# The newest tap of the RG-LRU's short convolution, for the core's own tokens, on ScalarE instead of TensorE

## The chip, the cores and the metric

One Trainium2 chip, all eight NeuronCores. A sequence of 2048 tokens is cut in two halves of 1024, one core each, and there are four sequences: core `2b+h` computes half `h` of sequence `b`. No data passes between cores. A core holds SBUF (128 partitions) and eight PSUM banks of 2 KB per partition. TensorE (PE), VectorE (DVE), ScalarE (ACT) and GpSimd (POOL) each work through their own instruction list in order and meet only at semaphores. The metric is the device time in microseconds of the slowest core.

## The reference, cut to what matters

```python
z = rms_norm(h) @ w_in + b_in
x_lru, g_lru, u_conf, g_conf = split(z)            # 1024, 1024, 2048, 1024 columns
xc = causal_depthwise_conv(x_lru, lru_conv_w, lru_conv_b)   # 4 taps: y[t] = b + sum_k w[k] * x[t-3+k]
r = sigmoid(xc @ w_gate_a + b_gate_a); i = sigmoid(xc @ w_gate_x + b_gate_x)
a = exp(-8 * r * softplus(-lam)); u = sqrt(1 - a*a) * i * xc
y_lru = associative_scan(a, u) * silu(g_lru)
y_conf = conformer_conv(u_conf, ...) * silu(g_conf)         # 31 taps, LayerNorm, pointwise
h = h + rms_norm(concat(y_lru, y_conf) @ w_out)
```

Tap `k = 3` is the newest: it multiplies the token itself.

## The kernel before, in words

Each core computes its own 1024 tokens ("own") and, for the recurrence's state, also the 1040 tokens before them ("prefix": 1024 and 16 meta tokens). Channels lie on partitions and tokens run along the free dimension. The program has four parts: RMS norm, transposes and the Conformer's GLU projections (to 175 us); the main loop over eight channel blocks `j` of 128 channels (175 to 388 us); the SiLU projections, LayerNorm and pointwise product (to 483 us); the output projection with the last norm (to 594 us). All orders are written out by hand, one instruction list per engine.

A turn of the main loop works on the prefix of block `j` and on the own tokens of block `j-1`. Its list on TensorE is: `xp(j,0)` (16 matmuls of a projection, 348 tokens), `conv4(True, j-1, 0)` and `conv4(True, j-1, 1)` (the own short convolution, two halves of 512 tokens), `xp(j,1)`, `gates(True, j-1, 0)` (one matmul for each of the gates r and i), `xp(j,2)`, `gates(True, j-1, 1)`, `gate_g(j,0)`, `conv31(2j)`, `gate_g(j,1)`, two prefix convolutions, and then the own projection `xo` in four pieces of 8 matmuls, with the third prefix convolution and the prefix gates between them, and `conv31(2j+1)`.

`conv4` (L503 and on) is a depthwise convolution done as a matrix product: four matmuls that accumulate in one PSUM bank, each with a diagonal 128x128 weight `dg4[:, 4j+k, :]` and the input `XL` shifted by `k`. `XL[j % 2]` (bf16) holds the projected prefix and own tokens of a block; `evac_xo` (L1094, two halves, semaphore `v_xo`) writes its own part. `evac_xc` (L1105, DVE) takes the finished convolution out of PSUM, adds the bias `lcb`, writes `XO` in f32 (`xmo` in the trace; the prefix has `XP`, `xmp`) and raises `v_xc`. POOL then casts it to bf16 (`cast_xc`, L1329, `xcbo`, semaphore `p_xcb`), and TensorE's `gates` (L526 and L530) read that. ScalarE takes the gates out of PSUM with tanh (`gate_r` L805, `gate_i` L813), DVE multiplies (`gate_in` L1113), and `decay` (L822, L823), `mult` (L828), `inject` (L1120) and the scans (L1125, L1140) follow. `XO` is reused: `decay` writes the squared decay over it, and `inject` (semaphore `v_u`) reads it last.

The convolutions and gates share the three PSUM banks 3, 4 and 7 in rotation (`CHAIN`): one may start when what lay in the bank three places earlier has been taken out. So the second own r gate waits for `evac_xc` of the second half, and the second own i gate for the tanh of the first own r gate. ScalarE's list at the seam of two turns is `gate_r` and `gate_i` of the prefix's last third, then `csq(2j+1)` (L840, the square of the Conformer sums), `decay(False, j)`, and the own gates of block `j`. DVE's list there is `evac_xo(j,0)`, `scan_o(j-1)`, `gate_in(False,j,0)`, `evac_xo(j,1)`, two `gate_in`, `evac_c(2j+1)` (L1171), `evac_xp(j+1,0)` (L1083), and the two own `evac_xc`. Block 7's own part comes after the loop, between the first SiLU projections.

Of the kernel before, what the change touches and what calls it, by code (L numbers as in the profile page):

```python
# [9 lines left out]
ALU = mybir.AluOpType  # L10
AF = mybir.ActivationFunctionType
# [4 lines left out]
TP = 1040  # L16
TO = 1024
EPS = 1e-6
KT = 16
NWIN = 6  # L20
NQ = 8
PT = [(0, 348), (348, 346), (694, 346)]
OT = [(0, 512), (512, 512)]
# [9 lines left out]
    "p_iota p_xcb "  # L33
    "v_set v_sd v_rs v_hb v_tr v_v v_vh v_vfix v_xp v_xfix v_xc v_i v_u v_hin v_hst v_scan v_yl v_c "
    "v_mu v_msq v_var v_sub v_cn v_pw v_tot v_sd2 v_rs2 v_res v_blank v_xlz a_trh v_trh "
    "a_lam a_sq a_sd a_tr a_ub a_ubh a_r a_i a_m2 a_a a_m a_g a_gc a_c2 a_ln a_rstd a_s "
    "a_osq a_sd2 "
    "t_tr t_ub t_ua t_ubh t_uah t_xp t_xo t_g t_gc t_cv t_ga t_gx t_c31 t_sq t_pw t_op"
).split()
# [44 lines left out]
def chain_bank(kind, own, j, t):  # L84
    return (3, 4, 7)[CHAIN.index((kind, own, j, t)) % 3]
# [58 lines left out]
def build_program():  # L144
# [24 lines left out]

    VC = {}  # L170
    c = 0
    for nm, w in (("b_in", 40), ("lcb", 8), ("bga", 8), ("bgx", 8), ("lam", 8), ("pwb", 8),
                  ("cdbP", 64), ("lnwP", 64), ("lnbP", 64)):
        VC[nm] = c
        c += w
# [8 lines left out]
    with stack:  # L184
        S = Sems()
# [64 lines left out]
        XL = [place("xl%d" % i, (2080,), BF16) for i in range(2)]  # L250
# [3 lines left out]
        XP = place("xmp", (TP,), F32)  # L254
# [3 lines left out]
        XO = place("xmo", (TO,), F32)  # L258
# [22 lines left out]
        PSB = [nc.alloc_psum_tensor("ps%d" % b, [128, 512], F32).ap() for b in range(8)]  # L281
# [46 lines left out]
        def _(e):  # L328
# [91 lines left out]
            for b in range(4):  # L420
                e.matmul(PSB[b], lhsT=row1[0:1, :], rhs=NROW[0:1, 512 * b:512 * b + 512], start=True,
                         stop=True).then_inc(S.t_np, 1)
# [80 lines left out]
            def conv4(own, j, t):  # L503
                t0, n = (OT if own else PT)[t]
                o = TP + t0 if own else t0
                sem, v = chain_free(S, "cv", own, j, t)
                e.wait_ge(sem, v)
                if own:
                    e.wait_ge(S.v_xo, 2 * j + 2)
                else:  # L510
                    e.wait_ge(S.v_xp, 3 * j + t + 1)
                    if t == 2:
                        e.wait_ge(S.v_xfix, j + 1)
                b = PSB[chain_bank("cv", own, j, t)]
                for k in range(4):
                    ins = e.matmul(b[:, 0:n], lhsT=dg4[:, j * 4 + k, :], rhs=XL[j % 2][:, o + k:o + k + n],  # L516
                                   start=(k == 0), stop=(k == 3))
                ins.then_inc(S.t_cv, 1)

            def gates(own, j, t):  # L520
# [165 lines left out]
        def _(e):  # L686
# [121 lines left out]
            def gate_i(own, j, t):  # L808
                t0, n = (OT if own else PT)[t]
                if own and t == 0 and j > 0:  # L810
                    e.wait_ge(S.v_yl, j)
                e.wait_ge(S.t_gx, chain_n(own, j, t))
                e.activation(out=(IO if own else IP)[:, t0:t0 + n], in_=PSB[chain_bank("i", own, j, t)][:, 0:n],  # L813
                             func=AF.Tanh, bias=vcol("hgx", j), scale=0.5).then_inc(S.a_i, 1)
# [20 lines left out]
            def csq(g4):  # L835
# [3 lines left out]
                    e.wait_ge(S.v_sum, 2 * (g4 - 2) + 2)  # L839
                e.activation(out=CSQ[g4 % 2], in_=C[:, 4 * g4:4 * g4 + 4, :], func=AF.Square).then_inc(S.a_c2, 1)  # L840

            e.wait_ge(S.v_set, 12)
            e.wait_ge(S.v_hb, 17)
            for j in range(8):
                if j > 0:
                    csq(2 * j - 1)
                    decay(False, j - 1)
                    gate_r(True, j - 1, 0)
                    gate_i(True, j - 1, 0)
                    gate_r(True, j - 1, 1)  # L850
                    gate_i(True, j - 1, 1)
                    decay(True, j - 1)
                csq(2 * j)
                if j > 0:
                    mult(False, j - 1)
                    mult(True, j - 1)
                silu_g(j, 0)
                silu_g(j, 1)
                gate_r(False, j, 0)
                gate_i(False, j, 0)  # L860
                gate_r(False, j, 1)
                gate_i(False, j, 1)
                gate_r(False, j, 2)
                gate_i(False, j, 2)

            def silu_gc(m):
                j, h = m // 2, m % 2
# [50 lines left out]
        def _(e):  # L918
# [179 lines left out]
            def evac_xc(own, j, t):  # L1098
                t0, n = (OT if own else PT)[t]
                e.wait_ge(S.t_cv, chain_n(own, j, t))  # L1100
                if own and t == 0 and j > 0:
                    e.wait_ge(S.v_u, 2 * j)
                if not own and t == 0 and j > 0:
                    e.wait_ge(S.v_u, 2 * j - 1)
                e.tensor_scalar(out=(XO if own else XP)[:, t0:t0 + n], in0=PSB[chain_bank("cv", own, j, t)][:, 0:n],  # L1105
                                scalar1=vcol("lcb", j), scalar2=None, op0=ALU.add).then_inc(S.v_xc, 1)

            def gate_in(own, j, t):
# [358 lines left out]
def _layout(inp):  # L1467
# [6 lines left out]
    def cols(v, n):  # L1474
        return np.asarray(v, f).reshape(n, 128).T
# [22 lines left out]
    for c in range(16):  # L1498
# [4 lines left out]
    vec = np.zeros((128, 512), f)  # L1503
    c = 0
    parts = [cols(inp["b_in"][0], 40), cols(inp["lru_conv_b"][0], 8), cols(inp["b_gate_a"][0], 8),
             cols(inp["b_gate_x"][0], 8), cols(inp["lru_lambda"][0], 8), cols(inp["conf_pw_b"][0], 8),
             phases(inp["conf_dw_b"][0]), phases(inp["conf_ln_w"][0]), phases(inp["conf_ln_b"][0])]
    for p_ in parts:
        vec[:, c:c + p_.shape[1]] = p_
# [40 lines left out]
```

## Time and profile before

| | us |
|---|---|
| median of 3 runs | 606.13 |
| the three runs | 605.23, 606.13, 716.21 |
| the profiled execution (device time) | 603.0 |
| its span, slowest core (core 1) | 601.5 |
| spans of the eight cores | 596.6 to 601.5 |
| busy: PE, DVE, ACT, POOL | 578.8, 340.1, 295.8, 85.6 |
| granted TensorE clock, core 1 | 0.995 of full speed |

The span runs from the first to the last instruction of a core; 1.5 us of the profiled execution's 603.0 lie around it. Matmuls are pipelined: a record's duration (379 ns for 512 columns) overlaps with the next record, so the chain of waits, which counts each stretch once, is the view for what a matmul costs on the way to the end.

### The profile page before, as it was taken

Reading aid. Unit: us, or ns where it says so; the run is one execution under the profiler, and the core shown is the slowest. Engines: PE = TensorE matmul, PEld = TensorE weight load, DVE = VectorE, ACT = ScalarE, POOL = GpSimd, SP = SyncE. Lnnn points to the kernel's source line nnn. Section 1 sums busy time; section 2 is a strip of 40 time slices with the busy share of each in tenths; the row PEclk is TensorE's granted clock in tenths of the full one; section 3 lists DMA queues with packets and bytes.
Section 4 is the critical chain, followed back from the end, with each engine's and each line's share of the span. In section 5 each row is a group of like instructions: output and inputs, shape, how many; then the busy total and the mean of one; then the engine's idle time right before and its main releaser. Section 6 shows DMA issues by size and latency. Waiting matters only on the chain.

```text
span 601.5 us, 11064 instructions; the slowest of 8 cores (596.6 to 601.5 us)
## 1 busy us (share of the span) xinstructions
PE 578.8 (96%) x3898; PEld 328.1 (55%) x3898; DVE 340.1 (57%) x502; ACT 295.8 (49%) x451; POOL 85.6 (14%) x129
## 2 busy tenths in 40 slices
PE   7679999999999999999999999999999999999994
PEld 2467866666655555555555655544554444444442
DVE  5355546551124587877787787839727605444433
ACT  2449576651224657576757666627994004212211
POOL 1002001001002041322313131522210000000000
PEclk9989999999999999999999999999999999999999
DMA  8998999964998454544444444299999303434441
GB/s 183 229 239 246 226 232 245 232 124 78 173 175 145 79 105 79 93 81 80 79 80 80 80 80 80 42 154 176 174 174 201 135 1 139 141 139 147 171 172 72
DMA packets 30407, 83.57 MB, mean 139 GB/s; under 512 B 11249, under 2 KB 11377, under 8 KB 26993
## 3 DMA queue, kind: packets, MB, share of 16 engines
q0 software_dynamic: 11952, 43.52, 43.4%
q1 hardware_dynamic: 18402, 39.34, 20.8%
q8 instruction: 33, 0.54, 0.4%
q14 instruction: 20, 0.16, 0.1%
HBM read 115.82 MB, written 10.55 MB: 210 GB/s over the span
## 4 chain that ended last, share of the span: by engine, by line
PE 90%; DMA 7%; DVE 1%; issue 1%; ACT 0%; DVEq 0%; SPq 0%; ACTq 0%
PE ps L353 53%; PE ps L662 18%; DMA xs<-xo 7%; PE ps L516 5%; PE ps L653 5%; PE ps L543 3%; PE ps L338 2%; PE ps L530 1%; PE ps L526 1%; PE ps L612 1%; PE ps L600 1%; DVE hnb L956 0%; PE ps L553 0%; DVE outt L1295 0%; ACT jk L692 0%
## 5 line engine op out<-in xcount | busy, mean ns | idle before, releaser
L353 PE MATMUL ps<-hnt,win 128*128 128x512 bf16 (+3 forms) x1584 | 265.0, 323 | 8.3 <-ACT hnt L705 3.2
L353 PEld LDWEIGHTS ps<-hnt,win 128*128 128x128 bf16 x1584 | 136.6, 98 | 115.0 <-issue 9.8
L911 ACT ACTIVATE jk<-ps 128x512 bf16<-128x512 f32 x32 | 19.1, 597 | 107.8 <-PE ps L662 107.6
L353 PE MATMUL ps<-hntp,win 128*128 128x346 bf16 (+2 forms) x480 | 63.0, 283 | 0.1
L662 PE MATMUL ps<-wout,yl 128*128 128x512 bf16 x256 | 60.0, 379 | 0.0
L662 PE MATMUL ps<-wout,yc 128*128 128x512 bf16 x256 | 60.0, 379 | 0.0
L353 PEld LDWEIGHTS ps<-hntp,win 128*128 128x128 bf16 x480 | 40.0, 97 | 20.3 <-issue 0.2
L1289 DVE TENSOR_TENSOR outt<-ps,npost 128x512 f32<-128x512 f32 x32 | 22.0, 690 | 45.3 <-ACT jk L911 45.2
L692 ACT ACTIVATE jk<-xs 128x2048 bf16<-128x2048 f32 (+1 forms) x17 | 32.4, 1909 | 28.2 <-DMA xs<-xo 20.5
L1321 POOL DMA_DIRECT2D win<-w_in_r x36 | 19.1, 532 | 189.3 <-PE ps L353 113.6
L662 PEld LDWEIGHTS ps<-wout,yc 128*128 128x128 bf16 x256 | 25.1, 98 | 30.2
L662 PEld LDWEIGHTS ps<-wout,yl 128*128 128x128 bf16 x256 | 25.0, 98 | 30.2
L956 DVE SCALAR_TENSOR_TENSOR hnb<-xs,vecs,npre 128x2048 bf16<-128x2048 f32 (+1 forms) x17 | 40.0, 2350 | 1.8
L1329 POOL CAST xcbp<-xmp 128x346 bf16<-128x346 f32 (+1 forms) x24 | 30.9, 1289 | 23.7 <-DVE xmp L1105 23.6
L516 PE MATMUL ps<-xl,dg__60 128*128 128x512 bf16 (+2 forms) x160 | 31.9, 338 | 0.0
L353 PE MATMUL ps<-hnt,wine 128*128 128x352 bf16 x192 | 29.5, 312 | 0.0
L840 ACT ACTIVATE csq<-c 128x512 f32<-128x512 f32 x16 | 10.1, 632 | 39.3 <-DVE c L1171 39.2
L805 ACT ACTIVATE rp<-ps,vecs 128x346 f32<-128x346 f32 (+1 forms) x24 | 13.2, 552 | 30.1 <-DVE vecs L1134 16.2
L653 PE MATMUL ps<-st,pw 128*128 128x512 bf16 x128 | 27.8, 379 | 0.0
L887 ACT ACTIVATE sprime<-c,vecs 128x128 bf16<-128x128 f32 x64 | 25.5, 482 | 2.2 <-DVE c L1235 2.2
L983 DVE SCALAR_TENSOR_TENSOR v<-ps,vecs,sg 128x352 bf16<-128x352 f32 x15 | 8.7, 581 | 27.6 <-PE ps L353 27.6
L1083 DVE TENSOR_SCALAR xl<-ps,vecs 128x346 bf16<-128x346 f32 (+1 forms) x24 | 13.9, 580 | 17.6 <-PE ps L353 17.6
(135 smaller groups left out, 715.7 us busy)
## 6 DMA issues: line engine op xcount, KB each, us to landing
win<-w_in_r POOLq DMA_DIRECT2D x36, 512.0 KB, 8.0
dg<-taps POOLq DMA_DIRECT2D x16, 640.0 KB, 8.2
xs<-xo SPq DMA_DIRECT2D x8, 1024.0 KB, 12.4
xs<-xp SPq DMA_DIRECT2D x8, 1024.0 KB, 14.8
wout<-w_out POOLq DMA_DIRECT2D x16, 512.0 KB, 16.0
xe<-xo SPq DMA_DIRECT2D x8, 1024.0 KB, 5.2
out<-outt SPq DMA_DIRECT2D x32, 256.0 KB, 2.1
vd<-v SPq DMA_DIRECT2D x8, 264.0 KB, 9.4
```

The lines of the kernel that those rows point to most:

```text
L353: ins = e.matmul(out, lhsT=WIN[win_slot(q)][:, k, :], rhs=rhs(k), start=(k == 0), stop=(k == KT - 1))
L516: ins = e.matmul(b[:, 0:n], lhsT=dg4[:, j * 4 + k, :], rhs=XL[j % 2][:, o + k:o + k + n], start=(k == 0), stop=(k == 3))
L543: ins = e.matmul(PSB[5][:, 128 * i:128 * i + 128], lhsT=DG[g4 % 2][:, 40 * i + 8 * m:40 * i + 8 * m + 8, :].rearrange("p a b -> p (a b)"), ...
L653: ins = e.matmul(PSB[PW_BANK[m % 8]], lhsT=PW[ci][:, co * 128:(co + 1) * 128], rhs=ST[:, ci, 4 * hh:4 * hh + 4, :].rearrange("p a b -> p ( ...
L662: return e.matmul(PSB[(i % 2) * 4 + dsl], lhsT=y[:, cc % 8, i * 128:(i + 1) * 128], rhs=WOUT[cc][:, dsl * 512:(dsl + 1) * 512], start=(cc ...
L692: e.activation(out=JK[0:n, :], in_=XS[i % 4][0:n, :], func=AF.Square, accum_out=SQ[i]).then_inc(S.a_sq, 1)
L887: e.activation(out=SP_[:, g, :], in_=C[:, g, :], func=AF.Silu, bias=vcol("lnbP", g), scale=vcol("lnwP", g)).then_inc(S.a_s, 1)
L911: e.activation(out=JK2, in_=PSB[(i % 2) * 4 + dsl], func=AF.Square, accum_out=OSQ[i][:, dsl:dsl + 1]).then_inc(S.a_osq, 1)
L956: e.scalar_tensor_tensor(out=HNB[i % 3][0:n, :], in0=XS[i % 4][0:n, :], scalar=RS[i], in1=NPRE[0:n, :], op0=ALU.mult, op1=ALU.mult).then_i ...
L1289: e.tensor_tensor(out=OUTT[i % 2][:, sl], in0=PSB[(i % 2) * 4 + dsl], in1=NPOST[:, sl], op=ALU.mult).then_inc(S.v_on, 1)
L1321: e.dma_start(out=WIN[win_slot(q)], in_=win_d[WIN_COL[q]]).then_inc(d_win[win_slot(q)], 16)
L1329: e.tensor_copy(out=(XCBO if own else XCBP)[:, t0:t0 + n], in_=(XO if own else XP)[:, t0:t0 + n]).then_inc(S.p_xcb, 1)
```

## The change

For the own tokens `conv4` issues three of its four matmuls (`OWN_PE_TAPS = 3`, taps 0 to 2). The newest tap and the bias are computed by ScalarE: `last_tap(j)`, one activation (Identity) of 128x1024 with scale `tap[4j+3]` and bias `lcb[j]`, reads `XL` and writes `XO` in f32. It stands behind `gate_i(False, j, 2)`, ahead of `csq(2j+1)`, and waits for `v_xo` (both halves of the own projection in `XL`) and for `v_u` of the block before. `evac_xc` of the own tokens, which was a TENSOR_SCALAR (PSUM plus bias), is now a TENSOR_TENSOR: it waits for `a_tap` and adds the PSUM bank to `XO` in place. The weights stand in 32 more columns of `vecs`, which its load at the start brings in. The prefix keeps four taps on TensorE.

```diff
+OWN_PE_TAPS = 3
...
-    for nm, w in (("b_in", 40), ("lcb", 8), ("bga", 8), ("bgx", 8), ("lam", 8), ("pwb", 8),
+    for nm, w in (("b_in", 40), ("lcb", 8), ("bga", 8), ("bgx", 8), ("lam", 8), ("pwb", 8), ("tap", 32),
...
-                for k in range(4):
+                nk = OWN_PE_TAPS if own else 4
+                for k in range(nk):
                     ins = e.matmul(b[:, 0:n], lhsT=dg4[:, j * 4 + k, :], rhs=XL[j % 2][:, o + k:o + k + n],
-                                   start=(k == 0), stop=(k == 3))
+                                   start=(k == 0), stop=(k == nk - 1))
...
+            def last_tap(j):
+
+                e.wait_ge(S.v_xo, 2 * j + 2)
+                if j > 0:
+                    e.wait_ge(S.v_u, 2 * j)
+                e.activation(out=XO, in_=XL[j % 2][:, TP + 3:TP + 3 + TO], func=AF.Identity, bias=vcol("lcb", j),
+                             scale=vcol("tap", 4 * j + 3)).then_inc(S.a_tap, 1)
...
                 gate_i(False, j, 2)
+                last_tap(j)
...
                 e.wait_ge(S.t_cv, chain_n(own, j, t))
-                if own and t == 0 and j > 0:
-                    e.wait_ge(S.v_u, 2 * j)
-                if not own and t == 0 and j > 0:
+                if own:
+                    e.wait_ge(S.a_tap, j + 1)
+                    e.tensor_tensor(out=XO[:, t0:t0 + n], in0=PSB[chain_bank("cv", own, j, t)][:, 0:n],
+                                    in1=XO[:, t0:t0 + n], op=ALU.add).then_inc(S.v_xc, 1)
+                    return
+                if t == 0 and j > 0:
                     e.wait_ge(S.v_u, 2 * j - 1)
-                e.tensor_scalar(out=(XO if own else XP)[:, t0:t0 + n], in0=PSB[chain_bank("cv", own, j, t)][:, 0:n],
+                e.tensor_scalar(out=XP[:, t0:t0 + n], in0=PSB[chain_bank("cv", own, j, t)][:, 0:n],
                                 scalar1=vcol("lcb", j), scalar2=None, op0=ALU.add).then_inc(S.v_xc, 1)
```

TensorE at the seam of two turns (here block 2's own convolution, inside turn 3), before:

```order
L543 MATMUL ps<-vp,dg_85 128x128 x20
L353 MATMUL ps<-hntp,win_66 128x348 x16
L516 MATMUL ps<-xl_87,dg__60 128x512 x8
L353 MATMUL ps<-hntp,win_66 128x346 x16
L526 MATMUL ps<-xcbo,wga 128x512
```

and after, the same place:

```order
L545 MATMUL ps<-vp,dg_85 128x128 x20
L354 MATMUL ps<-hntp,win_66 128x348 x16
L518 MATMUL ps<-xl_87,dg__60 128x512 x6
L354 MATMUL ps<-hntp,win_66 128x346 x16
L528 MATMUL ps<-xcbo,wga 128x512
```

The convolution has 6 matmuls where it had 8; nothing else moved on TensorE. ScalarE's list at that kind of seam, before:

```order
L813 ACTIVATE ip<-ps,vecs 128x346
L840 ACTIVATE csq_50<-c 128x512
L822 ACTIVATE xmp<-rp,vecs 128x1040
L823 ACTIVATE rp<-rp,vecs 128x1040
L805 ACTIVATE ro<-ps,vecs 128x512
```

and after:

```order
L815 ACTIVATE ip<-ps,vecs 128x346
L849 ACTIVATE xmo<-xl_87,vecs 128x1024
L842 ACTIVATE csq_50<-c 128x512
L824 ACTIVATE xmp<-rp,vecs 128x1040
L825 ACTIVATE rp<-rp,vecs 128x1040
L807 ACTIVATE ro<-ps,vecs 128x512
```

One activation of 1024 columns is new, ahead of `csq`, the two Exps and the first own r gate (`ro`).

## Rows read from the trace of the kernel before

**Rows 1.** The page: busy time by engine; the chain that ended last, by engine.
```profile
PE 578.8 (96%) x3898; PEld 328.1 (55%) x3898; DVE 340.1 (57%) x502; ACT 295.8 (49%) x451; POOL 85.6 (14%) x129
...
PE 90%; DMA 7%; DVE 1%; issue 1%; ACT 0%; DVEq 0%; SPq 0%; ACTq 0%
```
**Rows 2.** Stretches: us; busy PE, PEld, DVE, ACT, POOL; PE clock, DMA share, GB/s.
```profile
175.00:404.90 229.90, 229.90 (x1454) 127.76 (x1452) 165.31 (x226) 141.79 (x178) 61.65 (x79) 1.00 0.54 90
404.90:455.30 50.40, 50.40 (x330) 27.18 (x329) 29.77 (x36) 44.85 (x88) 8.97 (x17) 1.00 1.04 173
```
**Rows 3.** Chain of waits, block 2's own convolution: start us, us, what.
```profile
246.79 2.36 PE ps L353 x16
249.15 1.73 PE ps L516 x8
250.88 2.35 PE ps L353 x16
253.23 0.22 PE ps L526
```
**Rows 4.** Groups by line and shape: busy us, mean ns; idle before.
```profile
L1105 DVE TENSOR_SCALAR xmo<-ps,vecs 128x512 f32<-128x512 f32 x16 | 12.0, 751 | 2.8 <-PE ps L516 1.9
...
L1171 DVE TENSOR_TENSOR c<-ps,vecs 128x512 f32<-128x512 f32 x16 | 11.0, 690 | 10.5 <-PE ps L543 10.5
...
L823 ACT ACTIVATE ro<-ro,vecs 128x1024 f32<-128x1024 f32 x8 | 9.8, 1228 | 0.0
...
L828 ACT ACTIVATE xmo<-xmo,vecs 128x1024 f32<-128x1024 f32 x8 | 9.1, 1136 | 0.0
```
**Rows 5.** Timeline of ScalarE at that seam: start us, us, what, [idle before].
```profile
246.07 0.54 ACT L813 ACTIVATE ip<-ps,vecs 128x346 f32<-128x346 f32 x1
249.78 0.63 ACT L840 ACTIVATE csq<-c 128x512 f32<-128x512 f32 x1 [3.17 <-DVE c L1171]
250.42 1.28 ACT L822 ACT_TABLE_LOAD   x1
251.72 1.26 ACT L822 ACTIVATE xmp<-rp,vecs 128x1040 f32<-128x1040 f32 x1
252.88 1.24 ACT L823 ACTIVATE rp<-rp,vecs 128x1040 f32<-128x1040 f32 x1
254.03 0.67 ACT L805 ACTIVATE ro<-ps,vecs 128x512 f32<-128x512 f32 x1
```
**Rows 6.** Timeline of VectorE at the same seam.
```profile
247.41 0.79 DVE L1094 TENSOR_SCALAR xl<-ps,vecs 128x512 bf16<-128x512 f32 x1
...
249.54 0.57 DVE L1083 TENSOR_SCALAR xl<-ps,vecs 128x348 bf16<-128x348 f32 x1
250.19 1.55 DVE L1105 TENSOR_SCALAR xmo<-ps,vecs 128x512 f32<-128x512 f32 x2
253.34 0.58 DVE L1083 TENSOR_SCALAR xl<-ps,vecs 128x346 bf16<-128x346 f32 x1 [1.60 <-PE ps L353]
```
**Rows 7.** Timeline of TensorE's own gates after that seam.
```profile
253.06 0.38 PE L526 MATMUL ps<-xcbo,wga 128*128 128x512 bf16 x1
...
256.06 0.38 PE L530 MATMUL ps<-xcbo,wgx 128*128 128x512 bf16 x1
```
**Rows 8.** Timeline of GpSimd: the two own casts of block 2.
```profile
251.08 0.61 POOL L1329 CAST xcbo<-xmo 128x512 bf16<-128x512 f32 x1 [3.22 <-DVE xmo L1105]
251.87 0.61 POOL L1329 CAST xcbo<-xmo 128x512 bf16<-128x512 f32 x1 [0.18 <-DVE xmo L1105]
```
**Rows 9.** The same two engines later: block 7's second cast, and VectorE beside it.
```profile
394.79 0.94 POOL L1329 CAST xcbo<-xmo 128x512 bf16<-128x512 f32 x1 [0.18 <-DVE xmo L1105]
...
395.17 1.10 DVE L1162 TENSOR_TENSOR sums<-sums,csq 128x512 f32<-128x512 f32 x1
```
**Rows 10.** DMA: the load of vecs (issue to landing, us), and a stretch by busy time.
```profile
vecs<-vecs SPq DMA_DIRECT2D x1, 136.0 KB, 2.4
...
481.00:496.00 15.00, 15.00 (x71) 6.83 (x70) 1.50 (x2) 0.00 (x0) 0.00 (x0) 1.00 0.01 1
```

More of the change, by code:

```diff
@@ L35 @@
     "v_mu v_msq v_var v_sub v_cn v_pw v_tot v_sd2 v_rs2 v_res v_blank v_xlz a_trh v_trh "
-    "a_lam a_sq a_sd a_tr a_ub a_ubh a_r a_i a_m2 a_a a_m a_g a_gc a_c2 a_ln a_rstd a_s "
+    "a_tap a_lam a_sq a_sd a_tr a_ub a_ubh a_r a_i a_m2 a_a a_m a_g a_gc a_c2 a_ln a_rstd a_s "
     "a_osq a_sd2 "
@@ L1505, in _layout @@
     parts = [cols(inp["b_in"][0], 40), cols(inp["lru_conv_b"][0], 8), cols(inp["b_gate_a"][0], 8),
-             cols(inp["b_gate_x"][0], 8), cols(inp["lru_lambda"][0], 8), cols(inp["conf_pw_b"][0], 8),
+             cols(inp["b_gate_x"][0], 8), cols(inp["lru_lambda"][0], 8), cols(inp["conf_pw_b"][0], 8), lcw,
              phases(inp["conf_dw_b"][0]), phases(inp["conf_ln_w"][0]), phases(inp["conf_ln_b"][0])]
```

## The prediction

> **What bounds the kernel now.** I read four views in this order: the page, the busy time by stretch, the chain of waits, and the timelines of the four engines at one seam of the main loop. The page says that TensorE is busy 578.8 of 601.5 us, and that 90% of the chain that ended last runs on it [rows 1]. Busy time alone doesn't say that TensorE is never late, so the second view matters more: from 175.0 to 404.9 us, where all the touched instructions lie, TensorE is busy 229.90 of 229.90 us at a granted clock of 1.00, which is its 2.4 GHz level, and so it is from 404.9 to 455.3 us [rows 2]. In that stretch no matmul waits for anybody. VectorE is busy 165 us of the 230 there, ScalarE 142, POOL 62 [rows 2]. So what a matmul takes on TensorE is on the path, and what the other engines do is off it, as long as nothing comes later than TensorE asks for it.
>
> **What is removed.** Own convolutions stand in the chain as one piece of 8 matmuls of 512 columns in 1.73 us [rows 3], 0.216 us each, back to back with the projections on both sides. Two matmuls of every eight go, for eight blocks: 16 x 0.216 = 3.46 us. The weight loads overlap with matmuls, so I count nothing for them. Bounds of this term are tight: 3.4 to 3.5 us, because a matmul that streams 512 columns between others of its kind has no other price in the row.
>
> **What is added on ScalarE.** Eight activations of 128x1024 from SBUF to SBUF in f32. The trace has no Identity and none that reads bf16 `XL`. The nearest rows are the Exp with a scale and a bias taken from columns of `vecs`, 1.23 us, and the Sqrt with only a bias column, 1.14 us [rows 4]. `last_tap` has both columns, so I take 1.23 us, 9.8 us in all.
>
> Where does it lie? At block 2's seam `gate_i` ends at 246.61 and `csq` starts at 249.78 after 3.17 us of idle, waiting for VectorE [rows 5]. The new instruction is at the queue's head there and waits for the second half of `evac_xo`, which ends at 247.41 + 0.79 = 248.20 [rows 6]. It then runs to 249.43. Behind it are queued `csq`, the two Exps and the first own tanh. `csq` was going to start at 249.78, so 0.35 us are left and nothing moves. Its reader, `evac_xc`, starts at 250.19 in VectorE's order [rows 6], 0.76 us after the tap's end. So the wait for `a_tap` is already met. I cost ScalarE's part at nothing; the cover is those 3.17 us of idle time.
>
> If the cover is gone, the next thing to be late is a PE gate, by two ways. The first goes by VectorE and POOL: the first own cast ends at 251.08 + 0.61 = 251.69 [rows 8], and the first own gate stood at 253.06 [rows 7]. TensorE gets there 0.43 us sooner now (two matmuls), at 252.63, so 0.94 us are left. Together with the 0.76 us ahead of `evac_xc` the tap could end 1.70 us later than I say. The second goes by ScalarE itself: the second own i gate takes the bank that the first own tanh empties, which happens at 254.03 + 0.67 = 254.70 [rows 5], and TensorE wants it at 256.06 - 0.43 = 255.63 [rows 7]. That leaves 0.93 us, with the 0.35 us ahead of `csq` 1.28 us. This is the tighter one: **the tap may end 1.28 us late before TensorE waits at all.**
>
> The same seam comes for blocks 1 to 6. At block 7 there is more room, since no Exp follows it and VectorE waits for TensorE there. Block 0 has less work in front of it on VectorE.
>
> **What changes on VectorE and POOL.** Sixteen evacuations change from TENSOR_SCALAR at 751 ns to TENSOR_TENSOR from PSUM and SBUF. The nearest row is `evac_c`, of the same size and kind of operands, 690 ns [rows 4]. That is 0.06 us less each, about 1 us in all, off the path: VectorE sits idle 1.60 us soon after, until TensorE brings the next projection [rows 6]. The other end would be no gain at all. Either way zero.
>
> The first own cast on POOL runs beside the second evacuation. At block 7 a cast of the same size took 0.94 us instead of 0.61, beside two additions that read both operands from SBUF [rows 8, 9]. The new evacuation reads one operand from SBUF, the old one none. Bounds for the cast: nothing, or held until the second evacuation has ended, 0.6 us. Even that fits in the 0.94 us above, so I take nothing. The Trainium skill, "SBUF — State Buffer", § SBUF: two separate sides, says that VectorE and GpSimd exclude each other where VectorE's instruction has two SBUF inputs and GpSimd reads SBUF. By that rule the old and the new evacuation both leave the cast alone, which is the lower of my two bounds, and block 7's slow cast is what it forbids; the sum is the same by either.
>
> **The load at the start.** `vecs` grows from 136 KB to 152 KB. Its landing took 2.4 us [rows 10]; 16/136 of that, 0.28 us, is the upper bound, zero the lower. The first weights and token tiles queue behind it, where TensorE has to wait. I take 0.1 us.
>
> **The end.** Later loads are released by TensorE's progress and so move with it. The output weights are all in before they are needed: from 481 to 496 us, while the output projection has begun, the core moves 1 GB/s [rows 10], so no transfer is left there that the saved time could run into. The last norm after the last matmul is untouched.
>
> **Sum.** The profiled execution took 603.0 us, 1.5 us of it outside the span. 603.0 - 3.46 + 0.1 = 599.6 us, a difference of 3.4 us or 0.56%. The median of the runs shown is 606.13 us, 3.1 us above the profiled execution; with the same difference it comes to 606.13 - 3.4 = 602.7 us.
>
> **Rivals.**
>
> *ScalarE comes too late, and the kernel gets slower.* Place: `last_tap` at the seams of blocks 0 to 6. Mechanism: Identity doesn't share a function table with tanh, and a load of 1.28 us stands ahead of it, perhaps with another to get back. One load that could only start after the wait for `v_xo` moves the tap's end by 1.28 us, exactly the room, and costs nothing. Two cost the second one in full: 1.28 x 7 = 9.0 us, 599.6 + 9.0 = 608.6 us, on the runs' scale 611.7 us. It decides from 1.28 + 3.4/7 = 1.77 us of lateness on; below that the change still gains. For it: the trace doesn't show Identity. Against it: `csq` (Square) runs between tanh and the load for Exp without one of its own [rows 5], so simple functions seem to be at hand in the active set. The Trainium skill, "ScalarE: Activation LUTs", § Table sets: the hidden batching unit, says that identity is in every set, which speaks against this rival too. The same page (§ What ACT_TABLE_LOAD costs) prices a switch at about 2.66 us with a drain. The trace doesn't agree: the load starts at 250.42 and the Exp behind it at 251.72, 1.30 us [rows 5]. By the page's price one extra switch would already cost 1.38 us a seam, about 9.7 us. 6%.
>
> *Part of it is eaten.* The tap ends late by some tenths, because `evac_xo` ends later than at block 2, and a cast is held 0.6 us: together they exceed 0.94 us in some seams and TensorE waits. With a tap 1.2 us late and a cast 0.6 us late, 1.8 - 1.70 = 0.1 us a seam, under 1 us in all; with both 0.3 us worse, 0.4 us x 7 = 2.8 us. I put this case at 604.5 us on the runs' scale (about half of the gain). For it: VectorE is busy without a gap up to the seam. Against it: the rooms are several times the lateness that rows show. 9%.
>
> *The change brings nothing.* TensorE does 3.46 us less and the time is given back behind the loop, to a load or a chain that keeps its own pace. That gives 606.1 us. For it: the stretch from 404.9 to 455.3 us has the DMA at its fullest [rows 2]. Against it: TensorE waits for nothing there, and the loads are ready before the output projection needs them [rows 10]. 6%.
>
> **How the numbers follow.** The forecast has 78%, the rivals 6%, 9% and 6%, and 1% is left for what I don't see. The likeliest case gives 602.7 us. Its own spread is that of a median of few runs: the profiled execution was 3.1 us under the median, with 605.23 us between, so it may come out 2.5 us lower or 2 us higher. For 8 in 10 the range takes in the partly eaten gain and reaches to the case with no gain: 600.2 to 606.0 us. About 2% is what a measurement of this kernel can tell from no change, 12 us. No case is faster by that much: 1%. Only the slower rival with more than the two table loads would be slower by it: 2%. Within 2%: 97%.
>
> **What would show each step.** (1) The own convolution is a piece of 6 matmuls in 1.30 us in the chain of waits, and the main loop's stretch is 3.46 us shorter with TensorE still busy all of it. (2) The new activation takes 1.23 us and ends before VectorE's own `evac_xc` starts; the idle time before `csq` falls from 3.17 us to about 0.3 us; no table load is beside it. (3) The own `evac_xc` takes 690 ns, the casts stay at 0.61 us. (4) TensorE's first matmuls move by 0.1 us at most. The prediction is wrong if TensorE shows idle time at the own gates, if more table loads stand in ScalarE's list than before, or if the stretch from 405 us on is longer than it was.

## The result and the profile after

| | before | after |
|---|---|---|
| median | 606.64 us (4 runs) | 601.46 us (4 runs: 601.34 to 601.93) |
| ratio of the undisturbed runs | 1 | 0.9926, interval 0.9914 to 0.9938 |
| the same comparison repeated later (x4) | 1 | 0.9945, interval 0.9933 to 0.9957 |
| profiled execution: time, span of the slowest core | 603.0, 601.5 us | 601.4, 599.8 us |

One of the runs before, 716.21 us, was disturbed and is left out of the ratios. The kernel is faster by 0.55 to 0.74%, which is 3.3 to 4.5 us: clear of the noise here, and within the 2% that was called no change.

The page of the changed kernel:

```profile
PE 575.5 (96%) x3882; PEld 326.9 (54%) x3882; DVE 338.2 (56%) x502; ACT 304.9 (51%) x459; POOL 85.9 (14%) x129
...
PE 89%; DMA 7%; issue 1%; DVE 1%; ACT 0%; DVEq 0%; SPq 0%; ACTq 0%
```

Against [rows 1], TensorE has 16 matmuls less and 3.3 us less busy time, ScalarE eight instructions more and 9.1 us more, VectorE 1.9 us less. The main loop's stretch by busy time, to set against [rows 2]:

```profile
175.00:401.50 226.50, 226.38 (x1440) 126.17 (x1438) 163.43 (x226) 151.11 (x186) 61.80 (x79) 1.00 0.55 92
```

TensorE is busy 226.38 of 226.50 us. Almost all, but no longer all: 0.12 us are missing. They are what can be seen of one stall of 0.28 us; the record before it, which as always overlaps, hides the rest (x8, below). The chain of waits at block 2's seam, which answers to [rows 3]:

```profile
247.68 2.36 PE ps L354 x16
250.04 1.30 PE ps L518 x6
251.33 2.35 PE ps L354 x16
253.68 0.22 PE ps L528
```

The own convolution takes 1.30 us where it took 1.73, and nothing beside it has grown. Now ScalarE, VectorE, GpSimd and TensorE at that seam, for [rows 5 to 8]:

```profile
246.95 0.54 ACT L815 ACTIVATE ip<-ps,vecs 128x346 f32<-128x346 f32 x1
249.25 1.24 ACT L849 ACTIVATE xmo<-xl,vecs 128x1024 f32<-128x1024 bf16 x1 [1.75 <-DVE xl L1105]
250.67 0.63 ACT L842 ACTIVATE csq<-c 128x512 f32<-128x512 f32 x1 [0.17 <-DVE c L1185]
251.32 1.28 ACT L824 ACT_TABLE_LOAD   x1
...
254.92 0.67 ACT L807 ACTIVATE ro<-ps,vecs 128x512 f32<-128x512 f32 x1
```

```profile
248.30 0.80 DVE L1105 TENSOR_SCALAR xl<-ps,vecs 128x512 bf16<-128x512 f32 x1
...
250.43 0.57 DVE L1094 TENSOR_SCALAR xl<-ps,vecs 128x348 bf16<-128x348 f32 x1
250.92 1.28 DVE L1114 TENSOR_TENSOR xmo<-ps,xmo 128x512 f32<-128x512 f32 x2
253.79 0.58 DVE L1094 TENSOR_SCALAR xl<-ps,vecs 128x346 bf16<-128x346 f32 x1 [1.59 <-PE ps L354]
```

```profile
251.74 1.22 POOL L1343 CAST xcbo<-xmo 128x512 bf16<-128x512 f32 x2 [2.99 <-DVE xmo L1114]
```

```profile
253.52 0.38 PE L528 MATMUL ps<-xcbo,wga 128*128 128x512 bf16 x1
```

The new activation takes 1.24 us and ends at 250.49. `csq` waits only 0.17 us after it instead of 3.17 us, and for VectorE, not for the activation. No table load stands beside it. VectorE goes from `evac_xp` to the own evacuations without a gap, so `a_tap` is met when it is asked for. Both casts take 0.61 us.

Three segments cut from the chain of waits are used below. A: from the first prefix convolution to block 7's own one; seven own convolutions lie in it. B: from there to the last matmul, with one own convolution in it. C: from the last matmul to VectorE's end. They repeat within 0.15 us on all eight cores of a kernel, except A of x5 and x6 (0.2 us). What lies before A is the start, and that scatters by several us from core to core and from execution to execution: A begins between 174.6 and 179.4 us on the cores of the kernel before, and between 176.2 and 181.1 us on those of the changed kernel. The longer load of `vecs` is not needed for that difference: in x1, x9 and x11, which have the old `vecs`, A begins between 176.3 and 182.2 us. The table gives the slowest core.

| kernel | ratio (interval) | A us | B us | C us |
|---|---|---|---|---|
| before | 1 | 212.69 | 201.52 | 5.39 |
| changed | 0.9926 (0.9914 to 0.9938) | 209.92 | 201.09 | 5.04 |
| x1 TensorE's part alone | 0.9937 (0.9922 to 0.9953) | 209.64 | 201.10 | 5.39 |
| x2 ScalarE's part alone | 0.9996 (0.9987 to 1.0006) | 212.93 | 201.53 | 5.03 |
| x3 tap on VectorE | 0.9937 (0.9925 to 0.9949) | 210.08 | 201.05 | 5.03 |
| x4 changed, again | 0.9945 (0.9933 to 0.9957) | 209.95 | 201.05 | 5.02 |
| x5 activation twice | 0.9966 (0.9953 to 0.9979) | 211.38 | 201.09 | 5.05 |
| x6 activation three times | 1.0106 (1.0092 to 1.0120) | 219.29 | 201.09 | 5.05 |
| x7 two taps off | 0.9955 (0.9942 to 0.9969) | 211.40 | 200.62 | 5.03 |
| x8 changed, ScalarE's list shifted | one execution | 209.68 | 201.04 | 5.03 |
| x9 prefix tap off TensorE instead | 0.9997 (0.9988 to 1.0005) | 212.19 | 201.53 | 5.38 |
| x10 two taps off, other order | 0.9927 (0.9915 to 0.9938) | 209.44 | 200.67 | 5.03 |
| x11 before, VectorE's list shifted | one execution | 213.03 | 201.53 | 5.03 |

From before to after: A -2.77, B -0.43, C -0.35, together -3.55 us. The matmuls should give A -3.03 and B -0.43. So there are two things to explain, 0.27 us lost in A and 0.35 us won in C, besides the question of what hides the rest. In the two profiled executions the slowest core began A 1.76 us later after the change, which leaves 1.8 us of the 3.55 us: spans 601.5 and 599.8 us.

### The profile page after: what moved, and what is told of

It reads as the page before. It is cut to its first block, busy times and chain, and to the rows that moved or that the text cites. A ratio compares the mean times of both kernels' runs of the same rounds, so it can differ in the third digit from the quotient of the medians.

```text
span 599.8 us, 11064 instructions; the slowest of 8 cores (594.7 to 599.8 us)
## 1 busy us (share of the span) xinstructions
PE 575.5 (96%) x3882; PEld 326.9 (54%) x3882; DVE 338.2 (56%) x502; ACT 304.9 (51%) x459; POOL 85.9 (14%) x129
## 4 chain that ended last, share of the span: by engine, by line
PE 89%; DMA 7%; issue 1%; DVE 1%; ACT 0%; DVEq 0%; SPq 0%; ACTq 0%
PE ps L354 54%; PE ps L664 18%; DMA xs<-xo 7%; PE ps L655 5%; PE ps L518 4%; PE ps L545 3%; PE ps L339 2%; PE ps L532 1%; PE ps L528 1%; PE ps L614 1%; PE ps L602 1%; DVE hnb L967 0%; PE ps L555 0%; DVE outt L1309 0%; DVEq L185 0%
## 5 line engine op out<-in xcount | busy, mean ns | idle before, releaser
L518 PE MATMUL ps<-xl,dg__60 128*128 128x348 bf16 (+2 forms) x144 | 28.5, 333 | 0.0
L354 PEld LDWEIGHTS ps<-hnt,wine 128*128 128x128 bf16 x192 | 18.5, 98 | 9.3
```

The costliest lines, as they stand in the source:

```text
L354: ins = e.matmul(out, lhsT=WIN[win_slot(q)][:, k, :], rhs=rhs(k), start=(k == 0), stop=(k == KT - 1))
```

## The experiments

### x1 and x2: the two halves of the change apart

x1 is the kernel before with three own matmuls and nothing in place of the fourth, so that the newest own tap is missing:

```diff
-                for k in range(4):
+                nk = 3 if own else 4
+                for k in range(nk):
                     ins = e.matmul(b[:, 0:n], lhsT=dg4[:, j * 4 + k, :], rhs=XL[j % 2][:, o + k:o + k + n],
-                                   start=(k == 0), stop=(k == 3))
+                                   start=(k == 0), stop=(k == nk - 1))
```

> TensorE's part alone: the own convolution has three matmuls, nothing is added on ScalarE and the evacuation stays as it was, so the newest tap is missing from the own tokens' convolution. Theory A (only the 16 matmuls count): the main loop is 3.46 us shorter, the time 0.57% lower, ratio 0.994. Theory B (about 1 us of the 4.5 us comes from the ScalarE or VectorE side, such as the shorter evacuation): also 0.994 here, but clearly above the changed kernel's ratio of 0.9926. In the trace: TensorE without idle time in the main loop; the last norm shows which of the two lengths (201.5 or 201.9 us from the stats to the end) it has.

x2 is the changed kernel with all four matmuls back, so that the newest own tap counts twice:

```diff
-OWN_PE_TAPS = 3
+OWN_PE_TAPS = 4
```

> ScalarE's and VectorE's part alone: four matmuls stay on TensorE and the newest tap is added a second time, so the own convolution counts it twice. Theory A: nothing gained or lost on the path but 0.3 us at the start for the longer load of vecs: ratio 1.000 within 0.2%. Theory B: ratio 0.998, 1 us faster, because the gain beyond the matmuls sits here. The activation ends 0.7 us before VectorE wants it.

x1 gains 3.05 us in A and 0.42 us in B: 3.47 us, where 16 x 0.216 gives 3.46. Its ratio is 0.9937. x2 loses 0.24 us in A, wins 0.36 us in C, and its ratio is 0.9996: the eight activations, 9.9 us of ScalarE's time, and the new evacuations cost nothing that the runs can tell. So the gain is the matmuls' (theory A). Theory B wanted 1 us from ScalarE's or VectorE's side, and x2 doesn't have it. Both small differences, +0.27 in A and -0.35 in C, go with the other lists of ScalarE and VectorE, not with the matmuls. (The expectation for x1 names two lengths, 201.5 and 201.9 us; they were measured wrongly, and the pair that differs is C, 5.39 and 5.04 us.)

### x4: the changed kernel again

> The changed kernel once more, on the same chip and beside the same runs of the kernel before, so that the others can be set against it: ratio 0.9925 to 0.994. Theory A gives 0.9937 (3.46 + 0.35 us less in loop and last norm, 0.3 us more at the start) and puts the rest of the 4.5 us down to the start's scatter from execution to execution.

0.9945, just above the range of 0.9925 to 0.994 that I had expected. With the first comparison, 0.9926, the gain lies between 3.3 and 4.5 us. The steady part is -3.55 us, which is a ratio of 0.9941; it lies in the second interval, and the first one ends just below it, at 0.9938. A, B and C are the same as in the first profile within 0.03 us, so what differs between the two comparisons is the start. That it is the start's scatter is an inference from this; nothing was run to steady it.

### x5 and x6: how late may the tap be?

The activation is done twice (x5) or three times (x6) in a row, each behind the one before, and the evacuation waits for the last of them. x6, against the changed kernel:

```diff
-                e.activation(out=XO, in_=XL[j % 2][:, TP + 3:TP + 3 + TO], func=AF.Identity, bias=vcol("lcb", j),
-                             scale=vcol("tap", 4 * j + 3)).then_inc(S.a_tap, 1)
+                for rep in range(3):
+                    if rep:
+                        e.wait_ge(S.a_tap, 3 * j + rep)
+                    e.activation(out=XO, in_=XL[j % 2][:, TP + 3:TP + 3 + TO], func=AF.Identity,
+                                 bias=vcol("lcb", j), scale=vcol("tap", 4 * j + 3)).then_inc(S.a_tap, 1)
...
-                    e.wait_ge(S.a_tap, j + 1)
+                    e.wait_ge(S.a_tap, 3 * j + 3)
```

> The changed kernel with the new activation done twice in a row, so that it ends about 1.3 us later, just at the edge of the 1.28 us that I read as room. If the room is as read, VectorE waits about 0.6 us at the own evacuation, TensorE waits 0 to 0.2 us at each of the seven second own i gates, and the ratio is 0.994 to 0.997. If the tap's end were already on the path, every seam would be 1.3 us longer, 9 us in all, ratio 1.009. If there is far more room than read, no matmul waits at all.

> The new activation three times in a row, 2.6 us late, 1.3 us beyond the room. If the room is as read, TensorE shows a gap of about 1.3 us ahead of each of seven second own i gates, 9 us in all; less the gain of 3.8 us that makes the kernel 5 us slower than before, ratio 1.009. If the other way, by the evacuation and the cast (1.70 us of room), is what matters, the gap is 0.9 us and stands at the first own r gate, ratio 1.004. If ScalarE's delay can be caught up elsewhere, ratio under 1.000.

ScalarE, VectorE, GpSimd and TensorE of x6 at block 2's seam:

```profile
252.59 3.91 ACT L852 ACTIVATE xmo<-xl,vecs 128x1024 f32<-128x1024 bf16 x3 [1.75 <-DVE xl L1108]
256.40 0.61 ACT L842 ACTIVATE csq<-c 128x512 f32<-128x512 f32 x1
...
256.59 1.29 DVE L1117 TENSOR_TENSOR xmo<-ps,xmo 128x512 f32<-128x512 f32 x2 [2.25 <-ACT xmo L852]
...
257.42 0.61 POOL L1346 CAST xcbo<-xmo 128x512 bf16<-128x512 f32 x1 [5.33 <-DVE xmo L1117]
...
258.29 0.38 PE L528 MATMUL ps<-xcbo,wga 128*128 128x512 bf16 x1 [1.26 <-POOL xcbo L1346]
```

The whole chain can be read off: activation, evacuation, cast, gate, each waiting for the one ahead, and TensorE at the end with the first waits inside the loop: six of 1.25 to 1.27 us. Measured from the end of `evac_xo`, the tap ends 2.67 us later than in the changed kernel, and a turn is 1.59 us longer (first own r gates at 258.29 and 287.81, 29.52 us apart; 27.93 us in the changed kernel). In x5 it ends 1.34 us later and a turn takes 28.20 us (254.59 and 282.79), 0.27 us more. Both give the same room: 2.67 - 1.59 = 1.08 us and 1.34 - 0.27 = 1.07 us. I had read 1.28 us. The loss of a turn comes in two steps in x6, 1.42 us ahead of the first r gate (a record's last 0.16 us overlap with the next, so the profile names 1.26) and 0.16 us ahead of the second i gate. So the way by VectorE and the cast has 2.67 - 1.42 = 1.25 us of room, not 1.70, and ScalarE's own way, the tighter one as predicted, has 1.08. Most of what was missing in my sums is the handover between engines: 0.15 us from `evac_xo`'s end to the activation's start (249.10 to 249.25 in the changed kernel), and 0.26 us from the cast's end to the gate (258.03 to 258.29 here). That is 0.15 of the 0.20 us by which ScalarE's way was too wide, and 0.41 of the 0.45 us of the other.

A in x6 is 9.4 us longer than in the changed kernel: six turns of 1.59 us give 9.5. I had counted seven; at block 0's seam no first own gate waits.

### x3: the tap on VectorE

```diff
-                last_tap(j)
...
-                    e.wait_ge(S.a_tap, j + 1)
+                    e.wait_ge(S.v_tap, 2 * j + t + 1)
...
+            def tap_v(j, t):
+                t0, n = OT[t]
+                if t == 0 and j > 0:
+                    e.wait_ge(S.v_u, 2 * j)
+                e.wait_ge(S.v_xo, 2 * j + 2)
+                e.tensor_scalar(out=XO[:, t0:t0 + n], in0=XL[j % 2][:, TP + 3 + t0:TP + 3 + t0 + n],
+                                scalar1=vcol("tap", 4 * j + 3), scalar2=vcol("lcb", j), op0=ALU.mult,
+                                op1=ALU.add).then_inc(S.v_tap, 1)
...
+                if j > 0:
+                    tap_v(j - 1, 0)
+                    tap_v(j - 1, 1)
                 evac_xp(j, 0)
```

> The newest tap on VectorE instead of ScalarE, in two halves of 512 columns ahead of the evacuation. If VectorE's order has as much room at the seam as I read (0.94 us from the first own cast to the gate), two instructions of about 0.5 us each eat it just up, TensorE waits 0 to 0.2 us a seam and the ratio is 0.993 to 0.996. If it does not matter at all which engine takes the tap (the rule that multiplications belong on VectorE), the ratio equals the changed kernel's. If VectorE is the real limit of the main loop, the two halves push all that follows and the ratio is 1.00 or more.

```profile
251.38 0.99 DVE L1126 TENSOR_SCALAR xmo<-xl,vecs 128x512 f32<-128x512 bf16 x2
252.29 0.57 DVE L1093 TENSOR_SCALAR xl<-ps,vecs 128x348 bf16<-128x348 f32 x1
252.78 1.28 DVE L1113 TENSOR_TENSOR xmo<-ps,xmo 128x512 f32<-128x512 f32 x2
254.75 0.58 DVE L1093 TENSOR_SCALAR xl<-ps,vecs 128x346 bf16<-128x346 f32 x1 [0.69 <-PE ps L354]
```

VectorE does the tap in 0.99 us, ScalarE in 1.24. The Trainium skill, "ScalarE: Activation LUTs", § Rules for kernel authors, says to put multiplications and additions on VectorE, which per element is up to about three times as fast in bf16; the trace agrees as to which engine is faster, by 0.25 us in 1.24. In time it brings nothing: 0.9937, A 210.08 us. The 0.16 us more than with ScalarE are no price of the tap. In block 5 VectorE starts the prefix's `inject` 0.35 us late on all eight cores (it idles 2.20 us ahead of it, 1.85 us in the turn before), a delay of the kind that x8 and x11 are about; the other turns take 27.92 to 27.97 us, those of the changed kernel 27.92 to 27.94. Without its own late start each would have A at about 209.7 us (210.08 - 0.35, and 209.92 - 0.28 with ScalarE), an estimate. The tap takes 0.9 us of the 1.6 us that VectorE had free at the seam, and x7 shows what that room is good for.

### x8 and x11: an instruction that starts late

The 0.27 us in A are one event: an engine starts an instruction later than in the other turns, though all that it waits for is done as early as there. ScalarE's first prefix r gate of blocks 3 and 4 in the changed kernel, and TensorE's second pair of prefix gates of block 4:

```profile
271.46 0.55 ACT L807 ACTIVATE rp<-ps,vecs 128x348 f32<-128x348 f32 x1 [2.31 <-DVE vecs L1148]
299.67 0.55 ACT L807 ACTIVATE rp<-ps,vecs 128x348 f32<-128x348 f32 x1 [2.60 <-DVE vecs L1148]
...
299.93 0.31 PE L528 MATMUL ps<-xcbp,wga 128*128 128x346 bf16 x1
300.37 0.31 PE L532 MATMUL ps<-xcbp,wgx 128*128 128x346 bf16 x1
```

In the other turns from block 1 on ScalarE idles 2.31 or 2.32 us there, here 2.60. TensorE's i gate follows the r gate by 0.44 us instead of 0.15, because it wants the bank that this r gate empties. In VectorE's last norm the kernel before has a late start of the same kind; first before, then after:

```profile
594.52 0.16 DVE L1302 TENSOR_REDUCE vecs<-vecs 128x1 f32<-128x4 f32 x1 [2.76 <-ACT jk L911]
595.14 0.15 DVE L1304 TENSOR_SCALAR vecs<-vecs 128x1 f32<-128x1 f32 x1 [0.46 <-DVE vecs L1302]
```

```profile
593.08 0.16 DVE L1316 TENSOR_REDUCE vecs<-vecs 128x1 f32<-128x4 f32 x1 [2.76 <-ACT jk L922]
593.35 0.15 DVE L1318 TENSOR_SCALAR vecs<-vecs 128x1 f32<-128x1 f32 x1
```

x8 adds three tiny activations at the start of ScalarE's list in the changed kernel, x11 eight tiny writes at the start of VectorE's list in the kernel before:

```diff
...
-            e.activation(out=vcol("hin"), in_=vcol("one"), func=AF.Sqrt)
+            for n in range(4):
+                if n:
+                    e.wait_ge(S.a_pad, n)
+                e.activation(out=vcol("hin"), in_=vcol("one"), func=AF.Sqrt).then_inc(S.a_pad, 1)
```

```diff
...
+            for n in range(8):
+                if n:
+                    e.wait_ge(S.v_pad, n)
+                e.memset(vcol("hst", 0, 8), 0.0).then_inc(S.v_pad, 1)
```

> The changed kernel with three more tiny activations at the very start of ScalarE's list, while it is idle; nothing else changes. In the changed kernel ScalarE started one prefix r gate (block 4) 0.28 us late, once, in all eight cores, and TensorE waited 0.28 us for it. If that delay goes by the position in ScalarE's own list, it is gone here or shows at another instruction, and the main loop takes 209.6 us from the first prefix convolution to the last own one instead of 209.9. If it belongs to what happens at block 4, it stays there.

> The kernel before with eight tiny writes (8 columns) more at the very start of VectorE's list, which come into its idle time; nothing else changes. The kernel before and the two that leave VectorE's list as it was need 5.39 us from the last matmul to VectorE's end, those with a changed VectorE list 5.03 to 5.04, and the difference sits in one place where VectorE starts an instruction 0.35 us late. If that goes by the position in VectorE's list, the stretch takes 5.03 us here. If it comes from what the change computes, it stays at 5.39 us.

Both late starts go by the position in the engine's own list. In x8 the delay at block 4 is gone, and A takes 209.62 to 209.68 us on the eight cores, as in x1, where the changed kernel has 209.90 to 209.98. In x11 C falls from 5.39 to 5.03 us, but A rises by 0.34 us: the same 0.46 us of idle time has moved to an instruction in the loop, in front of the copy of the prefix's last state:

```profile
329.32 0.25 DVE L1135 TENSOR_TENSOR_SCAN ip<-rp,vecs,ip 128x16 f32<-128x16 f32 x1
330.03 0.15 DVE L1138 COPY vecs<-ip 128x1 f32<-128x1 f32 x1 [0.46 <-DVE ip L1135]
```

My expectation had only that C would fall, not that A would pay for it. And these are not the only late starts. The kernel before has another where nothing comes of it, here seen from ScalarE's `decay`, which waits for VectorE in blocks 2 and 3:

```profile
259.15 1.24 ACT L822 ACTIVATE xmo<-ro,vecs 128x1024 f32<-128x1024 f32 x1 [1.32 <-DVE io L1113]
287.88 1.24 ACT L822 ACTIVATE xmo<-ro,vecs 128x1024 f32<-128x1024 f32 x1 [1.69 <-DVE io L1113]
```

VectorE's `gate_in` starts 0.37 us late in block 3 (it idles 1.38 us, in block 2 1.01), on all eight cores. `csq`, next on ScalarE, otherwise idles 0.43 us; the delay ends there and no matmul moves. In x11 this one is gone too. What the engine does in that time no row shows.

### x9: as much work off TensorE, in another place

The delay at block 4 cost TensorE its full length, so the prefix gates had to be without room. x9 tests that. It is the kernel before with three matmuls in the prefix convolutions and nothing in place of the fourth, so that the prefix lacks its newest tap: 24 matmuls of 346 or 348 columns less, 0.147 us each, 3.5 us.

```diff
-                for k in range(4):
+                nk = 4 if own else 3
+                for k in range(nk):
```

> The kernel before with three matmuls in the prefix convolutions instead of the own ones: 24 matmuls of 346 or 348 columns fewer, 3.5 us of TensorE's work, as much as the change removed; the prefix lacks its newest tap and nothing is added in its place. If what counts is TensorE's work alone, the ratio is 0.994 as with the own taps. But the late r gate of block 4 showed that the prefix gates stand on a chain that has no room: conv31, csq, the square roots, the prefix scan and its last state, the first prefix r gate, and the bank that it empties for TensorE's second prefix i gate. That chain doesn't start earlier here. Then TensorE gains 0.44 us in the first turn only, waits about 0.4 us at the second prefix i gate in each of the other seven, and the ratio is 0.998 to 1.000.

TensorE's waits from 175 us on (us in total, times, the longest):

```profile
PE ps L527 <- DVE xmp L1106: 1.8, 7, 0.3
```

0.9997: the same amount of TensorE's work, taken away where the prefix convolutions stand (those of block 2 at 236.10 us in the kernel before, 13 us ahead of that block's own one), is worth next to nothing. A is 0.50 us shorter, from the first turn; in each of the other seven TensorE arrives 0.44 us sooner and waits as long. The place is the second prefix r gate, one matmul ahead of the one I named; it wants a bank from VectorE's third prefix evacuation, which stands behind the prefix scan. The chain of waits of x9 shows what leads to that gate (block 2; the small handovers between the pieces are left out):

```profile
233.86 1.14 PE ps L544 x20
235.09 0.70 DVE c L1172
...
236.58 1.28 ACT L829
237.88 1.17 ACT xmp L829
239.21 1.25 DVE ip L1121
...
241.62 2.28 DVE ip L1126
...
244.77 0.59 DVE xmp L1106
245.50 0.31 PE ps L527
```

It starts on TensorE with `conv31(2j)` and goes by `evac_c`, `csq`, a table load and the square root, `inject` and the prefix scan back to TensorE's gate. It takes 10.5 us from the end of `conv31(2j)`, and in the kernel before TensorE reaches the gate just when it ends (`evac_xc` of the prefix's last third ends at 243.02, the gate starts at 243.19). The prefix convolutions stand between its two ends: a matmul taken off there makes TensorE wait for the chain. The own ones stand ahead of its start, so that the whole chain comes sooner with them. So the own convolution and the prefix convolution, the same function, have rooms of about 1.1 us and of nothing at all.

### x7 and x10: two taps off

Own convolution with two matmuls; ScalarE as in the change; VectorE adds the second newest tap in two halves (`tap_v`, a SCALAR_TENSOR_TENSOR of `XL`, the weight and `XO`). x7 against the changed kernel:

```diff
-OWN_PE_TAPS = 3
+OWN_PE_TAPS = 2
...
-                    e.wait_ge(S.a_tap, j + 1)
+                    e.wait_ge(S.v_tap, 2 * j + t + 1)
...
+            def tap_v(j, t):
+                t0, n = OT[t]
+                e.wait_ge(S.a_tap, j + 1)
+                e.scalar_tensor_tensor(out=XO[:, t0:t0 + n], in0=XL[j % 2][:, TP + 2 + t0:TP + 2 + t0 + n],
+                                       scalar=vcol("tap", 4 * j + 2), in1=XO[:, t0:t0 + n], op0=ALU.mult,
+                                       op1=ALU.add).then_inc(S.v_tap, 1)
...
+                if j > 0:
+                    tap_v(j - 1, 0)
                 evac_xp(j, 0)
                 if j > 0:
                     evac_xc(True, j - 1, 0)
+                    tap_v(j - 1, 1)
                     evac_xc(True, j - 1, 1)
```

and x10 against x7:

```diff
                 if j > 0:
                     tap_v(j - 1, 0)
+                    evac_xc(True, j - 1, 0)
                 evac_xp(j, 0)
                 if j > 0:
-                    evac_xc(True, j - 1, 0)
                     tap_v(j - 1, 1)
                     evac_xc(True, j - 1, 1)
```

> A second tap taken off TensorE: the own convolution has two matmuls, ScalarE does the newest tap and the bias, and VectorE adds the second newest in two halves ahead of its evacuations. If the rule of the first step holds (0.216 us for every matmul taken off as long as nothing comes late), another 3.46 us go, less up to 0.6 us of waits at the first own gates, since VectorE's order gives the first cast 0.6 us later and TensorE comes 0.43 us sooner: ratio 0.988 to 0.990. If VectorE's order becomes the limit, TensorE shows gaps of 0.5 us or more at the first own r gate and the ratio stays at 0.994.

```profile
253.14 0.68 DVE L1114 TENSOR_TENSOR xmo<-ps,xmo 128x512 f32<-128x512 f32 x1
253.74 0.74 DVE L1125 SCALAR_TENSOR_TENSOR xmo<-xl,vecs,xmo 128x512 f32<-128x512 bf16 x1
...
253.95 1.00 POOL L1355 CAST xcbo<-xmo 128x512 bf16<-128x512 f32 x1 [3.82 <-DVE xmo L1114]
...
255.21 0.38 PE L528 MATMUL ps<-xcbo,wga 128*128 128x512 bf16 x1 [0.57 <-POOL xcbo L1355]
```

TensorE waits 0.57 us at the first own gates of blocks 1 to 6 but one, where it is 0.29 (0.73 us with the overlap), and the second tap's gain is lost with some more: A 211.40 us, ratio 0.9955. Part of it is the cast, 1.00 us beside the addition that reads two operands from SBUF. It ends 0.47 us after that addition. The Trainium skill, "SBUF — State Buffer", § SBUF: two separate sides, has such an instruction and a GpSimd instruction that reads SBUF exclude each other, and whichever starts first holds the port for its whole length. The trace agrees: the cast that starts 0.21 us behind the addition gets most of its 0.61 us after it, and in x10, where the cast starts first, the addition takes 0.89 us instead of 0.75.

> Two taps off TensorE, with VectorE's order at the seam mended: the first half's added tap and evacuation both stand ahead of evac_xp, and evac_xp ahead of the second half's. In the version before, the first cast started 0.5 us later and took 1.00 us instead of 0.61 beside the addition with two SBUF operands, and TensorE stood 0.57 us at each first own gate. Here the first cast should start at about the time it has in the changed kernel plus 0.2 us, take 0.61 us beside evac_xp, and TensorE should not wait: main loop 206.6 to 206.9 us from first prefix to last own convolution, ratio 0.988 to 0.990. If VectorE has no room for another 1.35 us a turn wherever it stands, gaps appear elsewhere and the ratio stays at 0.994.

```profile
253.54 0.61 POOL L1355 CAST xcbo<-xmo 128x512 bf16<-128x512 f32 x1 [3.54 <-DVE xmo L1114]
...
254.41 0.38 PE L528 MATMUL ps<-xcbo,wga 128*128 128x512 bf16 x1
```

The cast is back at 0.61 us and the own gates don't wait. Yet A is 209.44 us, not 206.6: from block 2 on TensorE loses 0.23 to 0.57 us a turn at the second prefix r gate, the place of x9. VectorE has no idle time left at the seam, `y_lru` and the own gates behind it come later, and with them the chain to the prefix gates, which is now set by the other engines and no longer by `conv31(2j)`: ScalarE's 0.43 us of idle time ahead of `csq` are gone. Late starts as in x8 and x11 have a part in it: ScalarE's in block 4 and one of VectorE's in block 5. A and B are together 0.9 us shorter than in the changed kernel, the ratio is 0.9927. It is the shortest kernel by its segments; against 0.9926 and 0.9945 for the changed one the times can't tell that.

## Why the prediction was right, and where it was not

**The time.** 602.7 us was predicted, in a range from 600.2 to 606.0; 601.46 us was measured. "Within 2%" held.

**The matmuls, 3.46 us: right.** x1 measures 3.47 us with nothing else changed, and the own convolution went from 1.73 to 1.30 us.

**ScalarE's part at nothing: right.** 1.23 us for each activation was read from the Exp; it takes 1.24. The cover was the 3.17 us of idle time ahead of `csq`, and x2's ratio of 0.9996 confirms it. The start was read 0.15 us too early, as I left the handover from VectorE out, so 0.17 us remained ahead of `csq` and not 0.35.

**The room, 1.28 us: right mechanism, size off.** It measures 1.08 us in two runs. The second way, by evacuation and cast, has 1.25 us and not 1.70. Nearly all of both errors is handovers of 0.15 and 0.26 us that I counted as zero. The rule that went with it, no loss up to the room and then the lateness in full, held: x5 loses 0.27 us a turn, x6 1.59 us.

**"The tap may end 1.28 us late before TensorE waits at all", and no other place was looked at: a step that missed.** I took the own seam for the tightest place because the change is there. The tightest is the prefix gates, where a start 0.28 us late on ScalarE cost TensorE 0.28 us at once. The change lengthened ScalarE's list, which moved a late start to just there: 0.27 us lost. I had the sum of TensorE's busy time, 229.90 of 229.90 us. It says "it never waits", which was true, but not "it has room everywhere", which I had taken for granted.

**"The last norm is untouched": missed, by 0.35 us in the other direction.** Its instructions are the same, but a late start in VectorE's list went away. The two misses nearly cancel, which is why 3.4 us of predicted and 3.55 us of steady gain lie so close. That is luck: nothing in the prediction weighed one against the other.

**VectorE and POOL at zero: right.** The evacuation takes 686 ns on average (predicted 690), both casts 0.61 us at the seams of the loop.

**The start, +0.1 us: not told apart.** That TensorE's first matmuls move by 0.1 us at most can't be read either, as the start scatters by several us. The first weight load is issued 4.25 us into the span on average over the nine profiles with the longer `vecs`, and 4.10 us over the four without, but they range from 3.93 to 4.60 and from 3.95 to 4.29 us.

**The rivals.** The slower one (two table loads, 608.6 us) didn't come: there is no load beside Identity. The Trainium skill's sentence that identity is in every set ("ScalarE: Activation LUTs", § Table sets: the hidden batching unit) agrees with the trace. Of "part of it is eaten" 0.27 us came, but by the late start and not as that rival had it: no own gate waited and no cast in the loop was held. Of "the change brings nothing" nothing came: B, behind the loop, is shorter by its two matmuls.

**What the runs gained beyond the prediction** (4.5 us in the first comparison, 3.3 in the second, 3.4 predicted) I put down to the scatter of the start, which stays an inference.

## What to carry to other kernels

A matmul taken off a TensorE that never waits is worth its full length only where no chain of the other engines spans it without room; x1 and x9 took away the same 3.5 us in the same function, and one gained 3.5 us and the other 0.5. So follow each chain that leaves TensorE and comes back to it round the whole turn, handovers of 0.15 to 0.26 us counted, and note its room before choosing which work to take off: ahead of the chain's start, not between its two ends. And a difference of 0.3 us in a kernel with a longer instruction list may be nothing but a late start at another position: shift the list by a few idle instructions before explaining it.

## What the runs showed of the hardware that I had not expected

Single instructions of a list start 0.28 us (ScalarE) or 0.35 to 0.37 us (VectorE) late, at the same instruction on all eight cores and in both profiles of the changed kernel, and they move or vanish when a few instructions are put in front of the list (x8, x11). It costs the full amount where the engine is on a chain without room: +0.34 us in A of x11, +0.24 to +0.27 us in A of x2 and the changed kernel; and nothing where there is room, as in block 3 of the kernel before. The cause behind it stays open.
